# Paired row-tiled score matmuls and a split last input projection in a two-layer attention and expert encoder

## What was changed

1. Banded and differential scores contract over the head's own 64 or 32 rows of the partitions, without zeros, and are issued in pairs: for each query tile, map m and map m+1 follow each other, on different rows and in different PSUM banks. The banded heads are taken in the order 0, 3, 1, 4, 2, 5, with the rows of the output weights reordered on the host to fit.
2. Scores have four banks in place of three; the group outputs have one in place of two, and go to free room in `shared` (`o_chunk`).
3. Job 8 is done in two halves among the turns; job 9 in single chunks in steps 3 to 8 of the loop. Their two key rotations move to VectorE's steps 1 and 9, the turned differential keys to step 10, and with them the first `freed_attn`.
4. Output jobs 1 and part of 2 run in the four steps after the last map; only then the rest.

```diff
-    kps = last[:, 2816:3328].rearrange("p (c t) -> p c t", c=SWA_KV)
-    qTd = last[:, 3328:3840].rearrange("p (c t) -> p c t", c=2)
+    kTs = last[:, 2816:3072]
+    qTd = last[:, 3072:3584].rearrange("p (c t) -> p c t", c=2)
+    kTd = last[:, 3584:4096].rearrange("p (c t) -> p c t", c=2)
...
-        room = msf if r == 10 else hTf[:, 1536:2048]
-        return room[:, 0:256], room[:, 256:512]
+        return (low[:, 0, 0:256], low[:, 1, 0:256]) if r == 10 else (hTf[:, 1536:1792], hTf[:, 1792:2048])
+
+    dk_rows = [rope_tmps(10)[0], rope_tmps(11)[0]]
+
+    def o_chunk(k):
+
+        if k >= NPLAIN // 2:
+            return hT[:, k, :]
+        at = 3072 + k * T if k < 4 else (k - 4) * T
+        return shared[:, at:at + T]
...
-    WOUT_BANKS = (7, 4, 5, 6)
+    WOUT_BANKS = (7, 2, 3, 5)
 
 
     IN_JOBS = [(0, 0, C_Q), (1, 1, C_Q), (2, 0, C_KV), (3, 1, C_KV), (4, 0, C_SQK), (5, 1, C_SQK),
-               (7, 0, C_VDQ), (2, 1, C_VDQ), (3, 0, C_DKV), (4, 1, C_DKV)]
+               (7, 0, C_VDQ), (2, 1, C_VDQ), (7, 0, C_DKV), (7, 1, C_DKV)]
 
     UQ_JOBS = [(3, 0, 0), (4, 0, 1), (5, 1, 0), (6, 1, 1)]
     UKV_JOBS = [(0, 0, 0), (1, 0, 1), (7, 1, 0), (2, 1, 1)]
     LOWT_BANKS = (0, 1, 6)
 
 
-    T_JOBS = [("sq", 5), ("sqk", 6), ("q0", 0), ("q1", 1), ("q2", 7), ("k0", 2), ("k1", 5), ("k2", 6), ("dq", 7), ("dk", 7)]
+    T_JOBS = [("sq", 5), ("sqk", 6), ("dq", 4), ("q0", 0), ("k0", 1), ("q1", 2), ("k1", 3), ("q2", 5), ("k2", 6), ("dk", 7)]
+    T_ACT, T_DVE = (0, 2, 3, 5, 7), (1, 4, 6, 8, 9)
...
-            scaled(kps[0:64, 0, :], v[0:64, 1, :], 1.0)
-            return scaled(kps[64:128, 1, :], v[64:128, 1, :], 1.0)
+            return scaled(kTs, v[:, 1, :], 1.0)
         if what == "dq":
             return scaled(qTd[:, :, :], v, DQK ** -0.5)
         if what == "dk":
-            for m in range(2 * DIFF_H):
-                r0 = 32 * (m % 4)
-                i = scaled(kpd[r0:r0 + 32, m, :], v[r0:r0 + 32, m // 4, :], 1.0)
-            return i
+            return scaled(kTd[:, :, :], v, 1.0)
...
-        for h in range(SWA_H):
-            c, b = h % 3, h // 3
-            yield (lambda qt, c=c: qTs[:, c, qt * P:(qt + 1) * P], kps[:, b, :],
-                   lambda kt, b=b: vsd[:, kt, b * HD:(b + 1) * HD], MLA_H * MLA_V + h * HD, "swa", h)
+        for n in range(SWA_H):
+            c, b = n // 2, n % 2
+            yield (lambda qt, c=c, b=b: qTs[64 * b:64 * b + 64, c, qt * P:(qt + 1) * P], kTs[64 * b:64 * b + 64, :],
+                   lambda kt, b=b: vsd[:, kt, b * HD:(b + 1) * HD], MLA_H * MLA_V + n * HD, "swa", 3 * b + c)
         for m in range(2 * DIFF_H):
-            h = m // 2
-            yield (lambda qt, m=m: qTd[:, m // 4, qt * P:(qt + 1) * P], kpd[:, m, :],
+            h, r0 = m // 2, 32 * (m % 4)
+            yield (lambda qt, m=m, r0=r0: qTd[r0:r0 + 32, m // 4, qt * P:(qt + 1) * P], kTd[r0:r0 + 32, m // 4, :],
...
-                for j in (8, 9):
-                    pe.wait_ge(s["rope_mul"], 12 * l + j - 1)
-                    project_in(j)
...
+                            elif what == "dk":
+                                t = pe.transpose(o, dk_rows[tt][:, c * P:(c + 1) * P], ident)
                             else:
-                                c0 = {"sq": 0, "sqk": 2, "dq": 4, "dk": 6}[what] + c
+                                c0 = {"sq": 0, "sqk": 2, "dq": 4}[what] + c
                                 t = pe.transpose(o, rq[:, tt, c0 * P:(c0 + 1) * P], ident)
-                            if pos == 0 and c == 0 and tt == 0:
+                            if what == "dk" and c == 0 and tt == 0:
                                 t.then_inc(s["freed_attn"], 1)
                     t.then_inc(s["T_ps"], 1)
 
-                pe.wait_ge(s["rope_add"], 12 * l + 4)
-                for pos in range(8):
-                    if pos < 2:
-                        pe.wait_ge(s["rope_mul"], 12 * l + 9 + pos)
-                    if pos == 2:
-                        pe.wait_ge(s["rope_add"], 12 * l + 10)
-                        pe.wait_ge(s["q_nope"], 4 * l + 4)
-                        pe.wait_ge(s["kv_sb"], 4 * l + 4)
-                    if pos == 5:
-                        pe.wait_ge(s["krope_sb"], l + 1)
-                    if pos == 6:
+                pe.wait_ge(s["rope_add"], 12 * l + 6)
+                pe.wait_ge(s["rope_mul"], 12 * l + 10)
+                for pos in range(3):
+                    turn_qk(pos)
+                pe.wait_ge(s["kv_sb"], 4 * l + 3)
+                project_in(8, 0, 4)
+                pe.wait_ge(s["rope_add"], 12 * l + 10)
+                pe.wait_ge(s["q_nope"], 4 * l + 4)
+                pe.wait_ge(s["kv_sb"], 4 * l + 4)
+                pe.wait_ge(s["krope_sb"], l + 1)
+                for pos in range(3, 9):
+                    if pos == 7:
                         pe.wait_ge(s["T_act"], 5 * l + 1)
-                    if pos == 7:
+                    if pos == 8:
                         pe.wait_ge(s["T_dve"], 5 * l + 1)
                     turn_qk(pos)
+                project_in(8, 4, KD)
...
-                    if j == 1 and k == 0:
+                    if j == 3 and k == 0:
...
+                FILL = {3: (0, 1), 4: (1, 2), 5: (2, 3), 6: (3, 5), 7: (5, 6), 8: (6, 8)}
+
+                def scores(maps_):
+
+                    for qt in range(TT):
+                        for m in maps_:
+                            mm = pe.matmul(ps[:, m % 4, qt * T:(qt + 1) * T], MAPS[m][0](qt), MAPS[m][1], start=True, stop=True)
+                            if qt == TT - 1:
+                                mm.then_inc(s["score_ps"], 1)
+
+                for t_ in range(NMAPS + 4):
+                    if t_ < MLA_H:
+                        if t_ % 2 == 0:
+                            pe.wait_ge(s["T_act"], 5 * l + 3 + t_ // 2)
+                            pe.wait_ge(s["T_dve"], 5 * l + 2 + t_ // 2)
+                        if t_ >= 4:
+                            pe.wait_ge(s["prob_ready"], NMAPS * l + t_ - 3)
+                        scores((t_,))
+                    elif t_ < NMAPS and t_ % 2 == 0:
+                        pe.wait_ge(s["prob_ready"], NMAPS * l + t_ - 2)
+                        if t_ == NPLAIN:
+                            pe.wait_ge(s["T_dve"], 5 * l + 5)
+                        scores((t_, t_ + 1))
+                    if t_ in FILL:
+                        if t_ == 3:
+                            pe.wait_ge(s["rope_mul"], 12 * l + 11)
+                        project_in(9, *FILL[t_])
...
+                    if t_ >= NMAPS:
+                        if t_ == NMAPS:
+                            pe.wait_ge(s["prob_ready"], NMAPS * l + NMAPS)
+                        for n in (2 * (t_ - NMAPS), 2 * (t_ - NMAPS) + 1):
+                            project(1 + n // (NPLAIN // 2), n % (NPLAIN // 2))
+                    if t_ == 10:
+                        pe.wait_ge(s["rope_add"], 12 * l + 12)
+                        turn_qk(9)
...
-                    if g_ >= 2:
-                        pe.wait_ge(*group_out(l, g_ - 2))
-                    bank = 5 + g_ % 2
+                    if g_ >= 1:
+                        pe.wait_ge(*group_out(l, g_ - 1))
+                    bank = 6
...
+                for k in range(2, NPLAIN // 2):
+                    project(2, k)
                 pe.wait_ge(*turned(l, NUNITS - 1))
                 for k in range(NPLAIN // 2):
-                    project(1, k)
+                    project(3, k)
                 pe.wait_ge(s["dnorm_ready"], l + 1)
                 for c in range(2):
                     for tt in range(TT):
                         t = pe.transpose(ps[:, 0, c * T + tt * P:c * T + (tt + 1) * P], odiff[:, tt, c * P:(c + 1) * P], ident)
                 t.then_inc(s["oT_ps"], 1)
-                pe.wait_ge(*group_out(l, len(GROUPS) - 1))
-                for k in range(NPLAIN // 2):
-                    project(2, k)
                 pe.wait_ge(s["oT_dve"], l + 1)
                 for j in range(4):
-                    for k in range(NPLAIN // 2 if j < 3 else 0, KD):
-                        if j == 3 and k == KD // 2:
-                            turn_h(l, 1, 0)
+                    if j == 3:
+                        turn_h(l, 1, 0)
+                    for k in range(NPLAIN // 2, KD):
                         project(j, k)
...
+                    if t_ in (0, 8):
+                        values_out(8 + t_ // 8)
...
+                    if t_ in (1, 9):
+                        tt = t_ // 8
+                        dve.wait_ge(s["v_sb"], 4 * l + 3 + tt)
+                        rope(l, 10 + tt, tt, ps[:, 7, 0:256], 8, 32)
...
+    heads = n["w_out"].reshape(L, 16, HD, D)
+    heads = np.concatenate([heads[:, 0:6], heads[:, 6:12].reshape(L, 2, 3, HD, D).swapaxes(1, 2).reshape(L, 6, HD, D), heads[:, 12:]], axis=1)
+    arrays["in_w_out_dram"] = by_p(heads.reshape(L, D, D), KD)
```

(52 more changed lines are left out.)

## The computation

```python
h = rms_norm(x, attn_norm[l])
(mq, mkv, mkr, sq, sk, sv, dq, dk, dv) = jnp.split(h @ w_in[l], points, axis=-1)   # w_in: 1024 x 2080
o_mla = mla_mixer(...)    # 6 heads, keys of 96 = 64 + 32 shared rotary, softmax
o_swa = swa_mixer(...)    # 6 query heads of 64 on 2 kv heads, |i-j| <= 128, a sink logit per head
o_diff = diff_mixer(...)  # 4 heads, two maps of key width 32 each: softmax(0) - lam * softmax(1)
x = x + jnp.concatenate([o_mla, o_swa, o_diff], axis=-1) @ w_out[l]
x = x + hier_moe(rms_norm(x, ffn_norm[l]), ...)   # best of 4 groups, then best 2 of its 8 experts
```

## The kernel as it stood

| what | value |
|---|---|
| time, median of 3 runs | 772.95 us |
| the profiled execution, its own time | 771.12 us |
| its span in the trace | 769.3 us |
| TensorE matmul (PE) busy | 672.7 us (87%) |
| VectorE (DVE) busy | 209.5 us (27%) |
| ScalarE (ACT) busy | 130.9 us (17%) |
| GpSimd (POOL) busy | 39.2 us (5%) |
| mean granted TensorE clock | 0.954 |
| first score matmul of the chain, layer 1 / layer 2 | 82.24 / 458.86 us |
| last output projection piece of the chain ends, layer 1 / 2 | 163.99 / 539.42 us |
| first 64 matmul records of gate and up (L784), layer 1 | 186.55 us, 7.07 us long |
| HBM read | 232.89 MB |

### One profiled run, no edit

The page is one execution under the profiler, slowest core; times in us unless marked ns, Lnnn a source line. Parts: engine busy times, 40 slices in busy tenths (PEclk is TensorE's granted clock), DMA queues, the critical chain, the costliest instruction groups (busy, mean ns, idle before and its releaser), DMA issues.

```text
span 769.3 us, 9455 instructions
## 1 busy us (share of the span) xinstructions
PE 672.7 (87%) x3622; PEld 361.8 (47%) x3622; DVE 209.5 (27%) x687; ACT 130.9 (17%) x375; POOL 39.2 (5%) x83
## 2 busy tenths in 40 slices
PE   6999699998999867767799997989799999999874
PEld 4564566455544322323255655654554543444321
DVE  2040776234211110100121338652520211111103
ACT  1021465001100000000102225630010100001001
POOL 2040000000000000000021300000000000000001
PEclk9999999797999999899999999989799999999998
DMA  9920940247999999999993039011889999999992
GB/s 372 431 91 1 376 171 1 109 162 322 430 428 426 427 429 426 428 426 427 424 429 155 1 125 420 3 52 58 368 323 428 427 428 426 427 428 428 426 428 109
DMA packets 18047, 234.57 MB, mean 305 GB/s; under 512 B 2000, under 2 KB 2128, under 8 KB 2768
## 3 DMA queue, kind: packets, MB, share of 16 engines
q1 hardware_dynamic: 17856, 233.87, 72.3%
q10 hardware_dynamic: 144, 0.07, 0.0%
HBM read 232.89 MB, written 1.05 MB: 304 GB/s over the span
## 4 chain that ended last, share of the span: by engine, by line
PE 65%; DMA 21%; DVE 8%; ACT 2%; issue 2%; DVEq 1%; POOLq 1%; SPq 0%; ACTq 0%
DMA ring<-expert_units_dram 21%; PE banks L579 15%; PE banks L784 12%; PE banks L657 8%; PE banks L798 7%; PE banks L546 6%; PE banks L811 6%; PE banks L682 3%; PE banks L609 2%; PE banks L616 1%; PE banks L713 1%; PE banks L536 1%; PE banks L720 1%; ACT ring L926 1%; PE banks L566 1%
## 5 line engine op out<-in xcount | busy, mean ns | idle before, releaser
L784 PE MATMUL banks<-ring,shared 128*32 128x512 f32 (+1 forms) x1024 | 143.5, 624 | 24.8 <-DMA ring<-expert_units_dram 24.4
L579 PE MATMUL banks<-ring 128*128 128x384 f32 (+2 forms) x320 | 112.7, 512 | 0.0
L784 PEld LDWEIGHTS banks<-ring,shared 128*32 128x32 f32 (+1 forms) x1024 | 38.7, 117 | 116.1 <-issue 74.7
L798 PE MATMUL banks<-ring,shared 128*32 128x512 f32 (+1 forms) x512 | 71.3, 607 | 21.3 <-DMA ring<-expert_units_dram 13.6
L579 PEld LDWEIGHTS banks<-ring 128*128 128x128 f32 x320 | 60.5, 190 | 49.4 <-issue 29.2
L657 PE MATMUL banks<-ring 128*128 128x512 f32 x128 | 62.5, 632 | 0.0
L1376 DVE SCALAR_TENSOR_TENSOR shared<-shared,cc,banks 128x256 f32<-128x256 f32 x19 | 9.1, 481 | 166.1 <-ACT shared L966 166.1
L798 PEld LDWEIGHTS banks<-ring,shared 128*32 128x32 f32 (+1 forms) x512 | 19.4, 115 | 61.6 <-issue 37.1
L546 PEld LDWEIGHTS banks<-shared,x 128*128 128x128 f32 x320 | 40.7, 203 | 13.0 <-issue 11.5
L546 PE MATMUL banks<-shared,x 128*128 128x128 f32 x320 | 42.1, 289 | 0.0
L1336 DVE TENSOR_TENSOR shared<-banks,cst 128x512 f32<-128x512 f32 x36 | 24.9, 692 | 62.4 <-PE banks L546 62.1
(11 more groups left out here) (189 smaller groups left out, 617.9 us busy)
## 6 DMA issues: line engine op xcount, KB each, us to landing
ring<-expert_units_dram SPq DMA_DIRECT2D x96, 2048.0 KB, 26.1
ring<-in_w_in_dram SPq DMA_DIRECT2D x16, 1040.0 KB, 25.2
ring<-in_w_out_dram SPq DMA_DIRECT2D x4, 2048.0 KB, 31.1
ring<-in_w_up_dram SPq DMA_DIRECT2D x2, 1632.0 KB, 29.8
cst<-const_dram SPq DMA_DIRECT2D x1, 1116.5 KB, 22.8
x<-in_x_dram SPq DMA_DIRECT2D x2, 512.0 KB, 4.3
out_dram<-ring SPq DMA_DIRECT2D x2, 512.0 KB, 2.7
g_fin<-in_final_norm_dram SPq DMA_DIRECT2D x1, 512.0 KB, 33.5
```

The lines of the kernel that those rows point to most:

```text
L579: mm = pe.matmul(ps[:, bank, 0:w], hT[:, k, tt * P:(tt + 1) * P], win[:, k, c0:c0 + w], start=(k == 0), stop=(k == KD - 1))
L784: mm = pe.matmul(ps[r0:r0 + w, gu_bank(l, i, j // 2), :].rearrange("p (w f) -> p w f", w=2), hTg[i % 2][:, k, r0:r0 + w], unit_gu(n)[:, k ...
L798: mm = pe.matmul(ps[r0:r0 + w, 4 + half, :], hidT[which][:, c, r0:r0 + w], unit_down(6 * i + 4 + half)[:, 2 * which + j, c, :], start=(whi ...
```

## On the chip

Faster: a run takes 2.9% less time than it did.

The changed kernel took 749.84 us (median of 4 runs, 744.75 to 750.63), the kernel before 772.18 us (median of 4 runs, 769.89 to 773.64). The ratio is 0.9708, with a 95% interval of 0.9683 to 0.9734. The span in the trace went from 769.3 to 748.8 us, the mean granted TensorE clock stayed at 0.954, and TensorE's busy time went from 672.7 to 662.4 us. TensorE's share of the chain of waits rose from 65% to 69%, and VectorE's fell from 8% to 5%. The trace is of the slowest of the four executions (750.63 us, mean clock 0.954); the fastest took 744.75 us, at 0.963, so a difference of a few microseconds between two single traces proves little by itself.

What follows compares the result with a forecast made beforehand. TensorE was taken to bound attention, except VectorE's chain in the first half of the maps and the tail's waits. Minus 7, plus 2, minus 3 and minus 4 gave minus 12 per layer, minus 24 in all: 749 us, range 738 to 762.

Steps and rivals of the forecast that it cites:

- Ahead of the maps: Before the first scores in each layer: job 9, half of 13.75 us of input jobs, moves between maps; minus 7 us.
- Crowding in the maps: Score maps of each layer: VectorE's work hardly grows, halved banded scores give TensorE room; plus 2 us allowed.
- Maps 12 on: TensorE-bound stretch from 110.3 us: pairing 14 maps saves 6.0 us of TensorE time, but only minus 3 per layer counts.
- Tail: After each layer's last map: eight output matmuls fill waits, the next output job shrinks, low clock may go; minus 4 us.
- Both layers count in full: Expert stage: the weight stream moves forward with attention, idle DMA has room for 24 us of loads; minus 24 us altogether.
- The way to be slower: Attention: rows don't run together, job 9 and late key turn stall pipeline; each layer loses 2 us, 777 us; chance 0.04.

## Afterwards

### Why the prediction was right, and where its steps were off

The prediction said 749 us, a gain of 24 us, 12 per layer; measured were 749.84 us and a gain of 22.3 us. The main cause of the gain is that TensorE's one-after-the-other work in the attention of each layer got shorter, by 8.7 us in layer 1 and 12.0 in layer 2 out of about 100, and that all of it reaches the end. By stage, the layers gained 7.6 us each ahead of the maps, lost 0.4 and 0.3 in maps 0 to 11, lost 0.8 and gained 1.8 in maps 12 to 17, and gained 2.3 and 2.9 in the tail. Three parts of the change make it, and each was undone by itself: with the zero padding put back the kernel took 759.15 us (9.3 more), with the eight output matmuls taken out of the steps after the last map 758.93 us (9.1 more), with the last input job whole ahead of the maps 755.83 us (6.0 more). The three sum to 24.4 us, a little over the whole, but they are not clean shares of it: each undoing also moved the low-clock stretches, and each difference is uncertain by a microsecond or more. The time came out within 1 us of the forecast partly by luck: the terms below were off by 0.6 to 3.8 us a layer, and their errors offset each other in part.

1. *Ahead of the maps: minus 7 per layer.* Measured 7.6 in both layers (18.4 to 10.8 us from the end of the up projections to the first scores). 6.9 of it is the job that left; with it put back ahead of the maps this stretch took 17.7 us. The other 0.8 is left for the rest of the reordering there, which wasn't tried by itself.

2. *Crowding in the maps: plus 2, because TensorE was idle there and halved banded scores give room.* Measured plus 0.4 and 0.3 for maps 0 to 11, so the term was sized too high, but the reason given, that the job fits in TensorE's idle time, holds for less than half of it. With the job out of the loop that stretch was 3.0 and 3.9 us shorter; in layer 2, 2.8 of its 6.9 us ran in time that had been idle. What balances the rest is the missing padding: with padding back, the stretch was 2.9 and 3.7 us longer. But halved scores did not give the job room, as the prediction had it: with padded keys the job made the stretch 3.4 and 4.0 us longer (29.2 and 28.6 us in the kernel before, 32.6 and 32.6 with the padding put back into the changed one), about as much as without. The two effects add up, as far as the clock allows to say (it was between 0.94 and 1.00 in these stretches).

3. *Maps 12 on, where TensorE is the bound: minus 3, half of the 6.0 us that 14 maps would save in pairs.* This is the term that was mis-sized most. Layer 2 gained 1.8 us and layer 1 lost 0.8. The pairs did run together: a pair took 1.06 us where two maps took 1.92 (1.06 and 0.86), which is 2.6 us for the three pairs of maps 12 to 17. In layer 2, at clock 1.00, only 1.8 of them arrived; about 0.45 went back because the turns of the probabilities behind each pair took 0.59 us in place of 0.44, a change of shape that the prediction left out. In layer 1 the granted clock of the stretch was 0.84, where the kernel before had 1.00: it stood at 0.50 from 104 to 110 us. The prediction took the full clock in this stretch for granted.

4. *Tail: minus 4, by filled waits and a better clock.* Measured 2.3 and 2.9 us. The filling itself is worth more: with it taken out, the tails took 38.4 and 39.5 us instead of 34.7 and 33.5. But idle time in the tail hardly shrank against the kernel before (2.6 and 3.0 us then, 2.6 and 2.6 now); unfilled, the changed tail would idle 4.1 and 3.9 us. The waits that the fill removed are mostly waits that the rest of the change had brought; which part brought them wasn't tried. The gain is in TensorE's busy time, 2.3 and 2.5 us less, at clock 0.90 and 0.95 instead of 0.86 and 0.91.

5. *Both layers count in full, since the weight stream moves with the attention.* Right. The wait for weights in the expert stage is 30.14 us after 30.16, starting 7.73 us earlier, and the stretches behind the two attentions changed by under half a microsecond. The later start of the first five weight units (the longest wait of a load for TensorE was 93.6 us instead of 70.7) cost nothing: DMA was busy at share 0.98 from 102.9 to 127.5 us, and then 0.15 until 131.0, before the next unit's room came free.

6. *The way to be slower: different rows don't run together, and the chunks of the job stall the pipeline, 777 us.* It was wrong in this kernel: with one map at a time, one took 1.06 us, and two together took 1.06 us. Its price was wrong too. With single maps, so that none ran together, and with the chunks in place, the kernel took 756.91 us, still 14 us faster than the kernel before beside it (771.30 us).

The Trainium skill, page "TensorEngine Tiling (Array Packing)", section Key Properties, says that tiles operate independently and can execute in parallel; this case's trace agrees, with 1.06 us for four matmuls on two row tiles against 1.92 for four on all rows, both behind the products with the values. The same section says that a change of the tiling mode drains the engine; the trace agrees here too: a map's two matmuls take 0.86 us behind work of their own shape and 1.06 behind the products with the values, which are cut by columns.

What stays open: why the changed kernel's clock falls in maps 12 to 17 of layer 1 and not of layer 2, although both layers run the same program. It was no accident of one trace: with the order inside a pair turned the two stretches took 16.1 and 13.8 us, and with the output matmuls taken out of the tail 15.9 and 13.8. TensorE's idle time ahead of it does not tell the layers apart (4.0 us in both), and more of it need not bring the fall: with the last input job whole ahead of the maps TensorE idled 7.0 and 6.8 us there, and maps 12 to 17 took 13.8 us in both layers.

### What to carry to other kernels

Taking a block of matmuls out of TensorE's queue and putting it between steps that wait for another engine pays only for the part that fits in the idle time: here a 6.9 us job cost 3.0 to 3.9 us in its new place, and making the matmuls beside it cheaper did not lower that (3.4 and 4.0 us beside the padded ones). Check such a move by the length of the stretch that takes the work in, not only of the one that loses it. Where TensorE waits at the end of a pipeline, ready matmuls put there can be worth more through the clock than through the idle time that they fill: here TensorE's own work got 2.1 and 4.7 us shorter, of the 3.6 and 6.1 us that they were worth. And where executions of one kernel differ as here, from 744.75 to 750.63 us at mean clocks from 0.963 to 0.954, compare stages at the same granted clock before giving a cause to a few microseconds.

### What the runs showed of the hardware

Matmuls of two score maps on different rows ran at once in both orders that were tried. Issued as map m, map m+1, map m, map m+1, a pair took 1.06 us; as m, m, m+1, m+1, it took 1.07, though only the middle two are neighbours on different rows there; I had expected about 1.5. In both orders the records start two by two, 0.01 us apart; a map alone starts its four records 0.2 to 0.3 us apart. The Trainium skill, page "TensorE: Matmul & The Clock Gate", section "Part 3: Packing small matmuls — row/col tiling", says that matmuls start and end strictly in the order of the program, while weight loads are pulled ahead of them. In strict order only the middle two of the turned order could overlap. The measured 1.07 us and the starts in pairs do not fit that, and the measurement decides.

A change of shape between neighbours cost about 0.20 us here: with one map in each step, the output projection's matmul behind a score on 32 rows took 1.06 us in place of 0.86. The score took 1.06 as well, where a padded one behind the same output matmul took 0.86 in the kernel before.

The granted clock decides several microseconds per layer, and it isn't the same in both layers: in the changed kernel the stretch of maps 12 to 17 took 16.3 us at clock 0.84 and 13.8 us at 1.00, with the same instructions. In its tail in layer 1, the eight output records from 127.86 us on took 5.06 us, with the granted clock at 0.50 until 131.0 us (the 1.2 GHz level), and the next eight 3.44 us at 1.00 (2.4 GHz).
